# Ten weight places split by kind instead of a ring of eight, in a fused attention and mixture-of-experts block

## What was changed

The ring of eight becomes ten places in two kinds. Places 0 to 7 take gate and up chunks, four for even experts and four for odd ones; places 8 and 9 take the two down chunks of every expert. Two of the ten lie in memory that the attention tiles and the residual `x_sb` use before: place 9 (`chunk8`) holds a down chunk, place 7 (`chunk9`) the last gate chunk of odd experts, which waits for the last read of `x_sb` (`s_xadd`). The small tiles of the expert loop move to other memory; `accT` keeps half of its blocks, `xjunk` becomes bfloat16, the final norm's weight is loaded once the experts are chosen, and the one of the norm before the experts after the bias parts have been copied.

```diff
+GATE_CHUNKS = 4
+PLACES = 10
...
+        chunk8, chunk9 = sb("chunk8", [P, 4, D], at=top[0]), sb("chunk9", [P, 4, D], at=late_at)
+        chunks = [ring[:, i] for i in (0, 1, 2, 3)] + [ring[:, i] for i in (5, 6, 7)] + [chunk9[:, :, :], ring[:, 4], chunk8[:, :, :]]
...
+        def place_of(n, i):
+            return GATE_CHUNKS * (n % 2) + i if i < GATE_CHUNKS else 2 * GATE_CHUNKS + i - GATE_CHUNKS
...
-            s = ring_slot(par, i)
-            per_expert = 16 * EXPERT_CHUNKS // RING
-            eng.wait_ge(ring_landed[s], n * per_expert + (16 * (j // RING + 1) - par * per_expert))
-            return ring[:, s]
+            c = place_of(par, i)
+            if i < GATE_CHUNKS:
+                eng.wait_ge(ring_landed[c], n * 8 + (16 * (par // 2 + 1) - 8 * par))
+            else:
+                eng.wait_ge(ring_landed[c], n * 16 + 16)
+            return chunks[c]
...
-            for i in range(3, SHARED // 2):
-                load_chunk(sp, 0, i, i)
+            load_chunk(sp, 0, 0, 3)
+            load_chunk(sp, 0, 0, 4)
+            load_chunk(sp, 0, 0, 5)
             for j in range(SHARED // 2, RING):
                 for i in range(2):
                     computed(sp, last_use(*CHUNKS[len(CHUNKS) - RAW + 2 * j - SHARED + i]))
-                load_chunk(sp, j // EXPERT_CHUNKS, j % EXPERT_CHUNKS, j)
-
-            def load_next(n, j):
-
-                e = n + (j + RING) // EXPERT_CHUNKS
-                sp.wait_ge(e_mul, n * EXPERT_CHUNKS + (j + 1))
-                load_chunk(sp, e if isinstance(e, int) else e % NE, (j + RING) % EXPERT_CHUNKS, j % RING)
+                load_chunk(sp, 1, 1, j - SHARED // 2)
+            sp.wait_ge(s_xadd, 1)
+            load_chunk(sp, 1, 1, 3)
+
+            def load_next(n, q, ahead):
+
+                for i in range(GATE_CHUNKS if ahead else 0):
+                    sp.wait_ge(e_mul, n * EXPERT_CHUNKS + (i + 1))
+                    load_chunk(sp, expert_of(n + 2), q + 2, i)
+                for i in range(GATE_CHUNKS, EXPERT_CHUNKS):
+                    sp.wait_ge(e_mul, n * EXPERT_CHUNKS + (i + 1))
+                    load_chunk(sp, expert_of(n + 1), q + 1, i)
...
+            act.wait_ge(s_sel, NT)
+            act.dma_start(gfin[:, :], ins["norm_final"].partition_broadcast(P)).then_inc(s_gf, 16)
             act.activation(stat[:, 34:35], stat[:, 16:17], ACT.Sigmoid)
             for signal in (e_y, e_st):
                 act.sem_inc(signal, 1)
-            act.wait_ge(s_bparts, 16 * 12)
-            act.dma_start(gfin[:, :], ins["norm_final"].partition_broadcast(P)).then_inc(s_gf, 16)
...
-            pool.wait_ge(s_cb, 1)
+            pool.wait_ge(s_bparts, 16 * 12)
             pool.dma_start(gffn[:, :], ins["norm_ffn"][0].partition_broadcast(P)).then_inc(s_gffn, 16)
```

More of the change, by code:

```diff
@@ L123 @@
 GATE_BANK, UP_BANK, TOKEN_BANK, Y_BANK = 4, 5, 6, 7
-assert len(CHUNKS) % RAW == 0 and UNROLL * EXPERT_CHUNKS % RING == 0 and NE % UNROLL == 0
+assert len(CHUNKS) % RAW == 0 and UNROLL % 2 == 0 and NE % UNROLL == 0
 def job_order():
@@ L240, in build @@
         stat = sb("stat", [P, 40])
-        gfin_at = top[0]
-        gfin = sb("gfin", [P, D])
-        bpart, = stacked(gfin_at, 4 * D, ("bpart", [P, 3, 512], BF16))
+        turn_at = top[0]
+        accT = sb("accT", [P, 2, 4, P])
         def const(name):
@@ L275, in build @@
         omem = sb("omem", [P, 2, T])
-        pbuf_at = top[0]
+        x_sb = sb("x_sb", [P, NT, D])
+        chunk8, chunk9 = sb("chunk8", [P, 4, D], at=top[0]), sb("chunk9", [P, 4, D], at=late_at)
+        chunks = [ring[:, i] for i in (0, 1, 2, 3)] + [ring[:, i] for i in (5, 6, 7)] + [chunk9[:, :, :], ring[:, 4], chunk8[:, :, :]]
         pbuf = sb("pbuf", [P, 3, 2, 512])
@@ L279, in build @@
         pcT = sb("pcT", [P, 2, T])
-        x_sb = sb("x_sb", [P, NT, D])
-        late_end = top[0]
         bufA_at = top[0]
@@ L284, in build @@
         cst1, braw = stacked(bufA_at, 8 * D, ("cst1", [P, NF - NK]), ("braw", [P, 512]))
+        small_at = top[0]
         vcol = sb("vcol", [P, 96])
-        ones, diag, rbs = stacked(gfin_at, 4 * D, ("ones", [P, P]), ("diag", [P, NT, P]), ("rbs", [P, T]))
+        ones, diag, rbs = stacked(turn_at, 4 * D, ("ones", [P, P]), ("diag", [P, NT, P]), ("rbs", [P, T]))
         w2 = sb("w2", [P, HD])
@@ L296, in build @@
         brt = sb("brt", [P, NE])
+        small_end = max(top[0], small_at + 4 * D)
+        top[0] = small_end
+        gfin, = stacked(small_at, small_end - small_at, ("gfin", [P, D]))
         lgt = sb("lgt", [P, NT, NE])
@@ L302, in build @@
         selb = sb("selb", [P, NT, NE], BF16)
+        eq_at = top[0]
         eq4 = sb("eq4", [P, NT, TOPK, NE])
@@ L307, in build @@
         cstage, = stacked(gffn_at, 4 * D, ("cstage", [P, NCONST - NF]))
-        accT, lgp, xjunk = stacked(pbuf_at, 4 * 3 * 2 * 512, ("accT", [P, NT, KD, P]), ("lgp", [P, NT, P]),
-                            ("xjunk", [P, 512]))
+        bpart, = stacked(gffn_at, 4 * D, ("bpart", [P, 3, 512], BF16))
+        lgp = sb("lgp", [P, NT, P])
+        xjunk = sb("xjunk", [P, 512], BF16)
+        xe, xg, aT, g_sb = stacked(
+            bufA_at, 8 * D, ("xe", [P, 4, 2, SLOTS]), ("xg", [P, 512]), ("aT", [P, 4, 2, SLOTS]), ("g_sb", [P, 512]))
+        s_sb, u_sb = stacked(gffn_at, 4 * D, ("s_sb", [P, 512]), ("u_sb", [P, 512]))
+        a_sb, = stacked(gffn_at, 2 * D, ("a_sb", [P, 512]))
+        y_sb, scat = stacked(turn_at, 4 * D, ("y_sb", [P, 512]), ("scat", [P, 2, T]))
+        gw, = stacked(eq_at, 2 * D, ("gw", [P, 2, NT, P]))
+        onehot = sb("onehot", [P, NT, SLOTS])
         assert top[0] <= nc.sbuf_usable_end, (top[0], nc.sbuf_usable_end)
[L313 to L316, removed]
         xn = bufA[:, :].rearrange("p (t d) -> p t d", t=NT)
@@ L337, in build @@
         raw_landed = [sem(f"raw_landed{i}") for i in range(RAW)]
-        ring_landed = [sem(f"ring_landed{i}") for i in range(RING)]
+        ring_landed = [sem(f"chunk_landed{i}") for i in range(PLACES)]
+        s_xadd = sem("x_added")
         s_ident, s_const, s_cst1 = sem("in_ident"), sem("in_const"), sem("in_const_rope")
@@ L415, in build, with chunk_source, load_chunk @@
         out_d = out[0].rearrange("(t p) d -> p t d", p=P)
-        def load_chunk(eng, e, i, s):
-            src, k = (w_gu, i) if i < 4 else (w_dn, i - 4)
+        def place_of(n, i):
+            return GATE_CHUNKS * (n % 2) + i if i < GATE_CHUNKS else 2 * GATE_CHUNKS + i - GATE_CHUNKS
+        def chunk_source(e, i):
+            src, k = (w_gu, i) if i < GATE_CHUNKS else (w_dn, i - GATE_CHUNKS)
             src = src[e] if isinstance(e, int) else src[bass.ds(e, 1)].rearrange("a p k n -> (a p) k n")
-            return eng.dma_start(ring[:, s].rearrange("p k n -> p (k n)"), src[:, k, :]).then_inc(ring_landed[s], 16)
-        def ring_slot(par, i):
-            return (EXPERT_CHUNKS * par + i) % RING
+            return src[:, k, :]
+        def load_chunk(eng, e, par, i):
+            c = place_of(par, i)
+            return eng.dma_start(chunks[c].rearrange("p k n -> p (k n)"), chunk_source(e, i)).then_inc(ring_landed[c], 16)
         def chunk_landed(eng, n, par, i):
-            j = EXPERT_CHUNKS * par + i
-            s = ring_slot(par, i)
-            per_expert = 16 * EXPERT_CHUNKS // RING
-            eng.wait_ge(ring_landed[s], n * per_expert + (16 * (j // RING + 1) - par * per_expert))
-            return ring[:, s]
+            c = place_of(par, i)
+            if i < GATE_CHUNKS:
[3 more added lines that the diff above has]
+            return chunks[c]
         def y_out(t):
@@ L482, in _ @@
                     computed(sp, "ct")
-                    load_chunk(sp, 0, 1, 1)
+                    load_chunk(sp, 0, 0, 1)
                 if c >= RAW:
@@ L500, in _ @@
             computed(sp, f"S{NU - 1}1")
-            load_chunk(sp, 0, 2, 2)
+            load_chunk(sp, 0, 0, 2)
             computed(sp, f"o{pair_of(NU - 1)}")
             sp.wait_ge(s_mrg, 4)
-            for i in range(3, SHARED // 2):
-                load_chunk(sp, 0, i, i)
+            load_chunk(sp, 0, 0, 3)
+            load_chunk(sp, 0, 0, 4)
+            load_chunk(sp, 0, 0, 5)
             for j in range(SHARED // 2, RING):
@@ L508, in _, with expert_of @@
                     computed(sp, last_use(*CHUNKS[len(CHUNKS) - RAW + 2 * j - SHARED + i]))
-                load_chunk(sp, j // EXPERT_CHUNKS, j % EXPERT_CHUNKS, j)
-            def load_next(n, j):
-                e = n + (j + RING) // EXPERT_CHUNKS
-                sp.wait_ge(e_mul, n * EXPERT_CHUNKS + (j + 1))
-                load_chunk(sp, e if isinstance(e, int) else e % NE, (j + RING) % EXPERT_CHUNKS, j % RING)
+                load_chunk(sp, 1, 1, j - SHARED // 2)
+            sp.wait_ge(s_xadd, 1)
+            load_chunk(sp, 1, 1, 3)
+            def expert_of(n):
+                return n if isinstance(n, int) else n % NE
+            def load_next(n, q, ahead):
[5 more added lines that the diff above has]
```

(20 more changed lines are left out.)

## The computation

```python
def clamped_swiglu(gu):
    gate, up = gu[..., :D_FF], gu[..., D_FF:]
    gate = jnp.minimum(gate, SWIGLU_LIMIT)
    up = jnp.clip(up, -SWIGLU_LIMIT, SWIGLU_LIMIT)
    return (up + 1.0) * (gate * jax.nn.sigmoid(SWIGLU_ALPHA * gate))

def moe_ffn(h, w_router, b_router, w_gate_up, b_gate_up, w_down, b_down):
    ...
    for e in range(N_EXPERTS):
        y = clamped_swiglu(hf @ w_gate_up[e] + b_gate_up[e]) @ w_down[e] + b_down[e]
        out = out + combine[:, e:e + 1].astype(hf.dtype) * y
    return out.reshape(B, S, D)
...
    x = x + moe_ffn(rms_norm(x, norm_ffn[l]), ...)
    return rms_norm(x, norm_final)
```

## The kernel as it stood

| what | us |
|---|---|
| time, median of 3 runs | 1188.8 (1188.8 to 1189.43) |
| time of the profiled execution | 1189.76 |
| span of the profiled execution | 1186.8 |
| TensorE busy with matmuls | 1124.8 (95% of the span) |
| VectorE busy | 261.5 (22%) |
| ScalarE busy | 177.2 (15%) |
| chain that ended last, TensorE | 62% of the span |
| chain that ended last, DMA of weights | 29% of the span |

### Profiler output for the unedited kernel

One profiled execution on the slowest core, in us unless ns is written; L12 is line 12 of the kernel. 1 busy time (PEld: TensorE's weight loads), 2 busy tenths in 40 slices (PEclk: granted clock), 3 DMA queues, 4 the chain that ended last, 5 costly groups with the idle time before them and its releaser, 6 DMA issues.

```text
span 1186.8 us, 13533 instructions
## 1 busy us (share of the span) xinstructions
PE 1124.8 (95%) x5463; PEld 492.9 (42%) x5463; DVE 261.5 (22%) x541; ACT 177.2 (15%) x386; POOL 24.5 (2%) x47
## 2 busy tenths in 40 slices
PE   8999999989999999999999999999999999999996
PEld 5988778633333333333333333333333333333331
DVE  1435664351111112111111111111111111111112
ACT  2422332021111111111111111111111111111112
POOL 0430000000000000000000000000000000000000
PEclk9999999999999999999999999999999999999999
DMA  9653524768999999999999999999999999999994
GB/s 314 242 172 144 213 72 142 274 240 337 431 431 430 432 431 431 432 431 431 431 430 433 431 431 432 431 431 432 431 432 431 431 433 431 431 430 431 431 430 206
DMA packets 51763, 440.85 MB, mean 371 GB/s; under 512 B 9862, under 2 KB 11192, under 8 KB 27160
## 3 DMA queue, kind: packets, MB, share of 16 engines
q1 hardware_dynamic: 50836, 438.94, 88.6%
q0 software_dynamic: 528, 0.92, 0.3%
q10 hardware_dynamic: 372, 0.62, 0.2%
HBM read 439.02 MB, written 1.05 MB: 371 GB/s over the span
## 4 chain that ended last, share of the span: by engine, by line
PE 62%; DMA 29%; DVE 6%; ACT 2%; issue 1%; DVEq 0%; SPq 0%; ACTq 0%
PE ps L865 37%; DMA ring<-in_w_gate_up 29%; PE ps L538 9%; PE ps L780 2%; PE ps L796 2%; DVE a_sb L1420 2%; PE ps L886 2%; DVE g_sb L1416 1%; DVE g_sb L1412 1%; PE ps L917 1%; PE ps L586 1%; ACT s_sb L1112 1%; PE ps L879 1%; PE ps L712 1%; PE ps L603 1%
## 5 line engine op out<-in xcount | busy, mean ns | idle before, releaser
L865 PE MATMUL ps<-ring,xe 128*64 128x512 f32 x2048 | 455.7, 597 | 32.1 <-DMA ring<-in_w_gate_up 32.1
L865 PEld LDWEIGHTS ps<-ring,xe 128*64 128x64 f32 x2048 | 144.8, 137 | 325.1 <-issue 249.6
L865 PE MATMUL ps<-ring,aT 128*64 128x512 f32 x1024 | 226.8, 595 | 0.0
L1412 DVE TENSOR_SCALAR g_sb<-ps 128x512 f32<-128x512 f32 x32 | 22.1, 692 | 759.4 <-PE ps L865 759.4
L865 PEld LDWEIGHTS ps<-ring,aT 128*64 128x64 f32 x1024 | 70.7, 137 | 133.9 <-issue 133.1
L538 PE MATMUL ps<-bufB,raw 128*128 128x256 f32 x512 | 112.8, 379 | 0.0
L538 PEld LDWEIGHTS ps<-bufB,raw 128*128 128x128 f32 x512 | 96.3, 190 | 12.6
L1112 ACT ACTIVATE s_sb<-g_sb 128x512 f32<-128x512 f32 x32 | 20.1, 629 | 506.1 <-DVE g_sb L1412 506.1
L886 PE MATMUL ps<-y_sb,scat 64*128 64x512 f32 x264 | 74.2, 640 | 0.7 <-ACT y_sb L1122 0.7
L865 PE MATMUL ps<-bufB,onehot 128*64 128x512 f32 x256 | 60.4, 592 | 0.1
L1122 ACT ACTIVATE y_sb<-ps 128x512 f32<-128x512 f32 x32 | 19.1, 597 | 206.8 <-PE ps L865 206.8
(11 more groups left out here) (226 smaller groups left out, 592.3 us busy)
## 6 DMA issues: line engine op xcount, KB each, us to landing
ring<-in_w_gate_up SPq DMA_DIRECT2D x128, 2048.0 KB, 30.5
ring<-in_w_down SPq DMA_DIRECT2D x64, 2048.0 KB, 35.0
raw<-in_w_in SPq DMA_DIRECT2D x18, 1024.0 KB, 7.2
raw<-in_w_out SPq DMA_DIRECT2D x4, 1024.0 KB, 4.8
raw<-in_w_mem_kv SPq DMA_DIRECT2D x2, 1024.0 KB, 6.5
raw<-in_w_up_nsa SPq DMA_DIRECT2D x4, 512.0 KB, 6.3
raw<-in_w_in SPq DMA_DIRECT2D x2, 560.0 KB, 11.8
x_sb<-in_x SPq DMA_DIRECT2D x2, 512.0 KB, 4.1
```

Of the source, the lines that this page charges most:

```text
L865: m = pe.matmul(ps[SLOTS * h:SLOTS * (h + 1), bank, :], lhs, rhs[:, 512 * h:512 * (h + 1)], start=start, stop=True, skip_group_check=True)
L1412: dve.tensor_scalar(g_sb[:, :], ps[:, GATE_BANK, :], LIMIT, None, ALU.min).then_inc(e_g, 1)
```

## Timing with the edit

The kernel needs nearly the same time, 0.40% more.

The changed kernel takes 1193.80 us (median of 6 runs, 1193.19 to 1196.08), the kernel before 1188.96 us (6 runs, 1188.80 to 1190.34). The ratio is 1.0040 with a 95% interval of 1.0028 to 1.0051: slower by 4.8 us. The forecast was 1193.7 us.

The account below looks back on a forecast made before the run. The weight stream was taken to bound the expert loop; two early chunks gain 9.7 us, but 1151.1 + 3.65 + 26.8 = 1181.5 us ends the last matmul 4.9 us later. Forecast 1193.7 us, range 1188 to 1197.5.

Parts of the forecast that it names:

- the loop is bound by the weight stream: Loop over 32 experts: the 16 DMA engines are full (share 1.01, 431 GB/s), while TensorE waits 32.1 us for gate chunks.
- two chunks fit into idle transfer time before the loop: Before the loop: about 10.9 us of idle DMA time take two more chunks, so later stream positions carry work 9.7 us sooner.
- the order costs more than that: End of the loop: down chunks fetched behind later gate chunks outweigh the 9.7 us gain, net plus 4.9 us.
- The forecast's own terms: Whole loop: minus 9.7 us for two early chunks, yet the last matmul ends 4.9 us later, at 1181.5 instead of 1176.67.
- the place of the last wait: End of the stream: position 190 of 192 becomes expert 30's second down chunk, landing at 1151.1 us, with remaining work behind it.
- The forecast's mechanism itself: Expert 30's second down chunk: its own matmuls (3.65 us), then all of expert 31 (26.8 us), follow its landing.
- The price of expert 31 behind that point: Behind expert 30's second down chunk: 3.65 us of its matmuls plus 26.8 us for expert 31.
- the placement: Rival from the experiments: earlier fetch brings nothing, new placement in memory makes the loss; 1193.8 us whatever the order; no chance given.
- the order counts only for the last chunks: Rival from the experiments, end of stream: only the very last chunks in flight matter; 1179 us turning at expert 24; no chance given.
- The forecast's way to the other side: End of the run: late down chunks cost nothing, 9.7 us stay whole, 1179.1 us; faster by over 0.2% had chance 0.14.

## Review

### Why the prediction was right

The main cause of the outcome: the change fetches two more weight chunks before the loop over the experts, which is worth 9.75 us, and it asks for each expert's down chunks behind the gate chunks of the expert after that one, which costs 12 to 15 us at the end of the run. With the order by kind but only the old eight chunks ahead the kernel took 1204.26 us, 15.1 over the 1189.14 of the kernel before. With ten chunks ahead and the same order it took 1193.80. With ten ahead and the order of use from expert 16 on, its turn smoothed, it took 1181.62 us, 7.8 under the kernel before on the same chip (ratio 0.9932, 0.9919 to 0.9946). With eight ahead and that smoothed order it took 1192.33. So with the addresses held still the order costs 12.2 us with ten ahead and 11.9 with eight, each beside a kernel whose transfers pause for 1.8 to 1.9 us at the turn. With that added, an estimate, it is about 14 us. The 15.1 us contain all the rest of the change too. Both signs are thus shown, each with the other part held still.

Step by step:

- That the loop is bound by the weight stream held: 431 GB/s and a DMA share of 1.01 before and after, with 32.1 us of waits for chunks before and 39.0 after.
- That two chunks fit into idle transfer time before the loop held. The DMA share between 226 and 276 us rose from 0.63 to 0.84, and TensorE got to expert 27's second down chunk 9.75 us sooner than with eight ahead, counted from the request that starts the stream (forecast 9.7). By the medians two chunks were worth 10.5 us in the order by kind, 7.9 with the order of use from expert 16 on, and 10.7 with its turn smoothed.
- That the order costs more than that held. The forecast's own terms give 9.7 + 4.9 = 14.6 us; measured are 15.1 us with all else of the change in it, and about 14 (12.2 and 11.9, each with the 1.8 to 1.9 us pause at the turn added) for the order alone.
- What missed, in the profiled execution, is the place of the last wait. The forecast let TensorE wait for the second down chunk of expert 30, at 1151.1 us, and counted the work behind it. TensorE began those matmuls at 1151.08 us, but without a wait. Its last wait ended at 1063.09 us, at expert 27. Behind it come 4.1 us of matmuls for the down bias, which lie between experts 27 and 28, and a stretch at reduced granted clock in which 64 gate matmuls took 16.46 instead of 13.90 us. From 1063.09 to 1151.08 are 87.99 us, 7.1 more than three experts at 26.96. The stream needs 87.5 us for three experts (29.17 each), so TensorE gains 6.6 us on it, loses 7.1, and comes 0.5 us behind the chunk. The two ways of counting thus meet at nearly the same microsecond, and the number owes part of its closeness to that coincidence.
- The forecast's mechanism itself is seen with only eight chunks ahead: there the same 64 matmuls took 15.60 us, and TensorE did wait at expert 30's second down chunk (0.95 us, to 1162.00). The profiled execution of the changed kernel was the slowest of six (1196.08 us; four of the others took 1193.2 to 1193.8), so in those the wait may have been where the forecast had it. No trace shows it.
- The price of expert 31 behind that point, 3.65 + 26.8 = 30.5 us in the forecast, was 31.5 (1151.08 to 1182.57). It includes a lower clock: between 1172 and 1180 us the granted clock was 0.79. With eight ahead, where these matmuls ran at full clock, it was 30.0.

The rivals: with the order of use back from expert 16 on, without the smoothing, the time fell by 9.2 us to 1184.64 with every new address left in place, so the placement is not the cause of the loss. That the order counts only for the last chunks also falls, by the trace and not by the time: with the order of use from expert 24 on the kernel took 1185.48 us, but its last wait was at expert 24 and TensorE gained 6.1 us by expert 27, where the 2.2 us for each expert foresee 6.6. The forecast's way to the other side, that the late place of the down chunks costs nothing and 1179.1 us result, did not come about; only with the order of use from expert 16 on and its turn smoothed did the kernel come within 2.5 us of it.

A change of order in mid-stream has a price of its own. Two down places hold only two chunks. Where the next expert's two down chunks are asked for directly behind this one's, each request waits until TensorE has used the chunk in its place, and the transfers run dry: with the order of use from expert 16 on, not smoothed, 40 us ran at 395 instead of 431 GB/s, 3.3 us. Smoothing means that one gate chunk is asked for in between. The Trainium skill, "DMA: Bandwidth & Descriptors", section Queues, rings and completion order, says that each DMA engine takes up the descriptors of one ring in ring order. The trace agrees: an expert's first down chunk landed 25.2 us (median) after it was asked for in the changed kernel (last number of the row: us from issue to landing).

```profile
ring<-in_w_down SPq DMA_DIRECT2D x32, 2048.0 KB, 25.2
```

That is five chunks of 4.87 us, its own and the four gate chunks asked for ahead of it, and the rest of the one in flight. So the order of asking is the order of landing here.

What stays open: with eight chunks ahead and the smoothed order of use the kernel was still at 1.0023 of the kernel before (1.0012 to 1.0034), 2.7 us; 1.8 us of it are a hole of the stream at the turn. From the start of the stream to the last wait its trace has 889.1 us without that hole, the kernel before 889.0. So what is left lies ahead of the loop or is scatter; the runs don't settle which.

### What to carry to other kernels

Where a kernel is bound by a stream of weights, deeper prefetch is worth the idle transfer time that it fills before the steady part, here two chunks of 4.87 us. Places split by kind let chunks be asked for out of the order of use. In the steady part that cost no transfer time here (431 GB/s either way), but at the end the chunk that is used first must not be asked for last: count the work that stands behind the last chunk TensorE waits for, and let the order of requests return to the order of use early enough that the faster engine can catch up. Where it turns, keep another transfer queued between a chunk and the next one for the same place; one gate chunk in between closed one hole here and left a smaller one an expert later.

### What the runs showed that was not expected

- The eight down-bias matmuls with only 32 rows between experts 27 and 28 (about 3.7 us at full clock) were followed by a drop of TensorE's granted clock although it never went idle. The kernel before has it too, with 0.67 from 1064 to 1074 us (stretch, columns as before):

```profile
1064.00:1074.00 10.00, 10.00 (x35) 3.02 (x36) 0.00 (x0) 0.00 (x0) 0.00 (x0) 0.67 1.01 431
```

In the profiled execution with the smooth turn and ten chunks ahead it did not drop (1.00 from 1054 to 1090 us), so it differs from one execution to another; at its largest it cost the next 64 matmuls 2.6 us (16.49 instead of 13.90).
- The time before the loop also varies with the clock: the first 128 matmuls at 11 us took 14.09, 15.42 or 16.98 us, and the request from which the weight stream starts came between 271.1 and 275.6 us in eight profiled executions. In a kernel bound by that stream, such a delay goes straight to the end: counted from that request, the last wait for a gate chunk with eight chunks ahead and the smoothed order ends 890.9 us later, against 889.0 in the kernel before, while the two ends lie 5.7 us apart, 3.8 of them from the later start.
